# A decoder layer on eight cores: full and half-width projection tiles alternate, and the barrier ahead of the sparse stage goes

## What was changed

`stage_end` and its semaphore go; in its place single waits: the stores of the last query rows are waited for ahead of the score copy of the third block (whose tile overlaps the staging buffers), and SyncE, VectorE, ScalarE and TensorE each wait for the one event that they need. The last query transpose (number 31) moves from the end of `pe_q` to behind the second fill tile, into PSUM bank 6. `fill_plan` now deals full (bz) and half (km, vm) tiles in turn, tile by tile, from two weight slots at a time, where eight full tiles came first and then loads of two tiles alternated. `zslot` picks the bounce buffer by how many tiles have used one so far, in place of the parity of the tile's number. Not shown: the lines that drop the five calls of `stage_end` and its semaphore.

```diff
@@ -360,12 +359,6 @@
         return self.psum[:, b, :].bitcast(BF16)
 
 
-    def stage_end(self, e, k):
-        e.drain().then_inc(self.STAGE.sem, 1)
-        e.wait_ge(self.STAGE.sem, 5 * k)
-
-
-
     def pe_proj(self, e, name, drained, lhs, rhs, n=512, kc=16, bank=None):
 
         b, before = self.banks.take(name, drained, bank)
...
@@ -727,7 +720,6 @@
         for k in range(16):
             self.pe_fill(e, 0, k)
         self.pe_qtr(e, 30)
-        self.pe_qtr(e, 31)
 
     def pe_iw(self, e, f):
         b, before = self.banks.take(("iw", f), (self.DVE, "wsel", 4 * f + 3))
...
@@ -739,7 +731,7 @@
         m.then_inc(self.PE.mark("iw", f), 1)
 
     def pe_qtr(self, e, u):
-        b, before = self.banks.take(("q", "tr", u), (self.DVE, "q", "T", u) if u < 16 else (self.ACT, "q", "T", u))
+        b, before = self.banks.take(("q", "tr", u), (self.DVE, "q", "T", u) if u < 16 else (self.ACT, "q", "T", u), 6 if u == 31 else None)
         if before:
             e.wait_ge(*before[0].at(*before[1:]))
         e.wait_ge(*self.POOL.at("q", "rope", u))
...
@@ -749,7 +741,7 @@
         i.then_inc(self.PE.mark("q", "tr", u), 1)
 
     def act_q(self, e):
-        for u in range(34):
+        for u in range(33):
             if u < 32:
                 ch, i, qs = self.q_where(u)
                 ps = self.bank(self.banks.of(("q", "raw", u)))
...
@@ -909,12 +901,24 @@
 
     def fill_plan(self):
 
-        mixed = [("km", 0), ("bz", 4), ("vm", 0), ("bz", 5), ("km", 1), ("vm", 1), ("bz", 6), ("km", 2), ("vm", 2), ("bz", 7), ("km", 3), ("vm", 3)]
-        loads = [("bz", q) for q in range(4)] + mixed + [("au", q) for q in range(4)] + [("az", q) for q in range(4)] + [("gate", q) for q in range(8)]
-        return [(kind, (4 if kind in ("au", "az", "gate") else 2) * q + j, load) for load, (kind, q) in enumerate(loads) for j in range(4 if kind in ("au", "az", "gate") else 2)], loads
+        halves = [("km", 0), ("vm", 0), ("km", 1), ("vm", 1), ("km", 2), ("vm", 2), ("km", 3), ("vm", 3)]
+        loads = [x for q in range(8) for x in (("bz", q), halves[q])]
+        units = []
+        for q in range(0, 16, 2):
+            for j in range(2):
+                units += [("bz", q + j, q), (halves[q // 2][0], 2 * halves[q // 2][1] + j, q + 1)]
+        for kind, count in (("au", 4), ("az", 4), ("gate", 8)):
+            for q in range(count):
+                units += [(kind, 4 * q + j, len(loads)) for j in range(4)]
+                loads.append((kind, q))
+        return units, loads
+
+    def zslot(self, u):
+
+        return sum(self.fill_kind(v) not in ("bz", "au") for v in range(u)) % 2
 
     def dsa_order(self):
-        order, late, done, where = [], [("filled", 0, 0)], [16], [5]
+        order, late, done, where = [("filled", 0, 0)], [], [16], [5]
         self.fill_bank[0] = 7
 
         def fill(k):
...
@@ -990,7 +994,7 @@
                 step(*ticks)
 
         fill(16)
-        step()
+        step(("qtr", 31, 0))
         for i in self.ORDER:
             score(i)
             if self.pos(i) >= 2:
...
@@ -1077,10 +1081,8 @@
 
     def zr_user(self, u):
 
-        v = u - 2
-        while v >= 0 and self.fill_kind(v) in ("bz", "au"):
-            v -= 2
-        return v if v >= 0 else None
+        users = [v for v in range(u) if self.fill_kind(v) not in ("bz", "au")]
+        return users[-2] if len(users) >= 2 else None
 
     def act_fill(self, e, u):
         kind, (c, hs) = self.fill_kind(u), self.fill_where(u)
...
@@ -1091,9 +1093,9 @@
         elif kind == "au":
             e.activation(out=self.AT[:, c, hs], in_=b, func=AF.Gelu).then_inc(self.ACT.mark("filled", u), 1)
         else:
-            v, z = self.zr_user(u), self.zr[u % 2]
+            v, z = self.zr_user(u), self.zr[self.zslot(u)]
             if v is not None:
-                e.wait_ge(*(self.POOL.at("gated", v) if self.fill_kind(v) == "az" else self.GOUT[v % 2].at(v)))
+                e.wait_ge(*(self.POOL.at("gated", v) if self.fill_kind(v) == "az" else self.GOUT[self.zslot(v)].at(v)))
             if kind == "km":
                 e.activation(out=z.bitcast(F32), in_=b[:, 0:256], func=AF.Copy).then_inc(self.ACT.mark("filled", u), 1)
             elif kind == "vm":
...
@@ -1105,20 +1107,20 @@
         c, hs = self.fill_where(u)
         if self.fill_kind(u) == "az":
             e.wait_ge(*self.ACT.at("filled", u))
-            e.tensor_tensor(out=self.AT[:, c, hs], in0=self.AT[:, c, hs], in1=self.zr[u % 2], op=ALU.mult).then_inc(self.POOL.mark("gated", u), 1)
+            e.tensor_tensor(out=self.AT[:, c, hs], in0=self.AT[:, c, hs], in1=self.zr[self.zslot(u)], op=ALU.mult).then_inc(self.POOL.mark("gated", u), 1)
 
     def sp_fill(self, e, u):
-        kind, z = self.fill_kind(u), self.zr[u % 2]
+        kind, z = self.fill_kind(u), self.zr[self.zslot(u)]
         n = self.units[u][1]
         if kind in ("km", "vm", "gate"):
             e.wait_ge(*self.ACT.at("filled", u))
             if kind == "km":
-                e.dma_start(out=self.km_d[n], in_=z.bitcast(F32)).then_inc(self.GOUT[u % 2].mark(u), 16)
+                e.dma_start(out=self.km_d[n], in_=z.bitcast(F32)).then_inc(self.GOUT[self.zslot(u)].mark(u), 16)
             elif kind == "vm":
                 c = n // 2 * 256
-                e.dma_start(out=self.vm_d[n % 2][:, c:c + 256], in_=z[:, 0:256]).then_inc(self.GOUT[u % 2].mark(u), 16)
+                e.dma_start(out=self.vm_d[n % 2][:, c:c + 256], in_=z[:, 0:256]).then_inc(self.GOUT[self.zslot(u)].mark(u), 16)
             else:
-                e.dma_start(out=self.g_d[n], in_=z).then_inc(self.GOUT[u % 2].mark(u), 16)
+                e.dma_start(out=self.g_d[n], in_=z).then_inc(self.GOUT[self.zslot(u)].mark(u), 16)
 
 
 
...
@@ -1132,6 +1134,7 @@
         e.dma_start(out=self.qb[self.pos(q) % 2], in_=self.q_d[q].rearrange("p (c t) -> p c t", c=8)).then_inc(self.Q[self.pos(q) % 2].mark(q), 16)
 
     def sp_dsa(self, e):
+        e.wait_ge(*self.POOL.at("q", "rope", 31))
         for i in self.ORDER[:2]:
             self.sp_qb(e, i)
         for kind, i, n in self.dsa_order():
...
@@ -1144,7 +1147,7 @@
             elif kind == "filled":
                 self.sp_fill(e, i)
         for u in (self.NFILL - 2, self.NFILL - 1):
-            e.wait_ge(*self.GOUT[u % 2].at(u))
+            e.wait_ge(*self.GOUT[self.zslot(u)].at(u))
 
     def pe_prod(self, e, i, n):
         c, p = self.idx_steps(i)[n]
...
@@ -1205,6 +1208,9 @@
         two = self.ago(i, 2)
         if two is not None:
             e.wait_ge(*self.DVE.at("negm", two, (4 * (two + 1) + 7) // 8 - 1))
+        if self.pos(i) == 2 and c == 0:
+            for u in range(28, 32):
+                e.wait_ge(*self.SPILL[u % 4].at(u))
         e.wait_ge(*(self.PE.at("masked", i) if c == i else self.PE.at("wsum", i, 8 * c + 7)))
         e.activation(out=self.Sb[self.pos(i) % 2][:, c * 512:(c + 1) * 512], in_=self.bank(self.banks.of(("score", i, c))), func=AF.Copy).then_inc(self.ACT.mark("S", i, c), 1)
 
...
@@ -1338,7 +1345,10 @@
 
     def pe_dsa(self, e):
         for kind, i, n in self.dsa_order():
-            if kind == "prod0":
+            if kind == "qtr":
+                self.pe_qtr(e, i)
+                e.wait_ge(*self.ACT.at("k", "ikT", 7))
+            elif kind == "prod0":
                 e.wait_ge(*self.IQ[self.pos(i) % 2].at(i))
                 e.wait_ge(*self.DVE.at("wsel", NB - 1))
                 self.pe_prod(e, i, 0)
...
@@ -1357,8 +1367,11 @@
                 self.pe_otr(e, i, n)
 
     def act_dsa(self, e):
+        e.wait_ge(*self.DVE.at("wsel", NB - 1))
         for kind, i, n in self.dsa_order():
-            if kind == "idx":
+            if kind == "qtr":
+                self.act_qT(e, i)
+            elif kind == "idx":
                 self.act_relu(e, i, n)
             elif kind == "S":
                 self.act_score(e, i, n)
...
```

More of the change, by code:

```diff
@@ L116, in __init__ @@
         self.POOL = self.counter("pool_done")
-        self.STAGE = self.counter("stage_done")
         self.CONST = self.counter("const_in", 16)
@@ L1930, in tensor_program @@
         self.pe_q(e)
-        self.stage_end(e, 1)
         self.pe_dsa(e)
```

## The program it belongs to

```python
h = rms_norm(x, norm_gain)
proj = h @ w_in                                  # split into a_u, a_v, a_z, b_q, ..., b_z, i_q, ..., g_a, g_b, g_m
# sparse attention, per block of 128 queries
rel = relu(einsum('bthd,bsd->bths', iq, ik) * IDX_DIM ** -0.5)
score = einsum('bth,bths->bts', iw, rel)         # causal mask, then the 256 best keys of each query
y_b = attention(q, k, v, chosen keys) * silu(b_z)
# memory branch
kvm = rms_norm(mem, mem_norm_gain) @ w_mem_kv    # the "km" and "vm" tiles
y_m = attention(qm, km, vm) * silu(m_z)
y_a = silu(a_z) * gelu(a_u) * spatial_gate(a_v)
out = x + (sigmoid(g_a) * (y_a @ w_a) + sigmoid(g_b) * (y_b @ w_b) + sigmoid(g_m) * (y_m @ w_m)) @ w_out
```

## The kernel as it stood

| | |
|---|---|
| time, median of 3 runs | 1746.14 us |
| lowest of the 3 runs | 1745.31 us |
| profiled execution: time, span | 1752.76 us, 1751.2 us |
| spans of the 8 cores | 1731.0 to 1751.2 us |
| TensorE busy | 1645.7 us (94%) |
| VectorE, ScalarE, GpSimd busy | 51%, 51%, 22% |
| a full fill tile at full clock, start to next start | 338.01 to 341.46: 3.45 us |
| a half fill tile | 19 matmuls in 2.25 us, so 16 in 1.9 us |
| store of a km tile, in the chain of waits | 8.00 us at 423.16 |
| the stretch from 472 to 500 us | TensorE busy 27.82 us, clock 0.90, DMA share 0.83 |
| the stretch from 420 to 432 us | TensorE busy 8.76 us, clock 1.00, DMA share 1.20 |

### Its profile

How to read it: one execution, slowest core, us unless ns; L and a number is a source line. 1 busy time by engine, 2 the same in 40 slices (tenths; PEclk the granted TensorE clock), 3 DMA queues, 4 the chain that set the end, 5 groups by cost and what they waited for, 6 DMA issues and landing times.

```text
span 1751.2 us, 30652 instructions; the slowest of 8 cores (1731.0 to 1751.2 us)
## 1 busy us (share of the span) xinstructions
PE 1645.7 (94%) x9918; PEld 838.7 (48%) x10080; DVE 884.9 (51%) x1397; ACT 896.8 (51%) x1539; POOL 390.3 (22%) x526
## 2 busy tenths in 40 slices
PE   2999999898899999999999999999999999999999
PEld 1777744444443434444546554444444444444444
DVE  3788733258869495799999702234412111121121
ACT  3788633576687887878889764745210100101000
POOL 0244474411200022100100110025432221222100
PEclk9999999999899999999999999999999999999999
DMA  9655976679833233244130096335564356484572
GB/s 178 222 196 192 235 103 112 108 86 156 120 50 49 37 49 49 43 76 67 31 59 8 10 180 101 49 61 96 97 95 80 66 82 111 73 157 96 117 190 78
DMA packets 181608, 173.66 MB, mean 99 GB/s; under 512 B 24272, under 2 KB 166864, under 8 KB 176848
## 3 DMA queue, kind: packets, MB, share of 16 engines
q0 software_dynamic: 130416, 94.87, 38.7%
q1 hardware_dynamic: 46144, 67.36, 13.1%
q10 hardware_dynamic: 4896, 9.46, 1.5%
HBM read 248.17 MB, written 18.35 MB: 152 GB/s over the span
## 4 chain that ended last, share of the span: by engine, by line
PE 78%; DVE 8%; DMA 4%; ACT 4%; issue 4%; POOL 1%; DVEq 0%; ACTq 0%; POOLq 0%; SPq 0%
PE ps L375 45%; PE ps L1074 13%; DVE junkb L1245 4%; PE ps L1159 4%; PE ps L1285 3%; PE ps L1271 3%; PE ps L1269 3%; PE ps L1177 2%; DVE xs L608 2%; DMA wkv<-w_in 1%; PE ps L462 1%; DMA zr<-gate_rows 1%; DMA km_rows<-zr 1%; PE ps L1069 1%; ACT relu L1192 1%
## 5 line engine op out<-in xcount | busy, mean ns | idle before, releaser
L1245 DVE TENSOR_SCALAR_CACHE_REDUCE junkb<-S,bis 128x512 uint8<-128x512 f32 (+7 forms) x160 | 417.2, 2608 | 0.4 <-issue 0.4
L375 PE MATMUL ps<-hT,wl 128*128 128x512 bf16 x1510 | 343.7, 380 | 5.4 <-DVE accm L1879 3.9
L1192 ACT ACTIVATE relu<-ps 128x1024 bf16<-128x1024 f32 x288 | 279.1, 1021 | 81.3 <-PE ps L1159 80.9
L1074 PE MATMUL ps<-hT,wf 128*128 128x512 bf16 x1229 | 293.6, 383 | 14.4 <-issue 6.1
L375 PEld LDWEIGHTS ps<-hT,wl 128*128 128x128 bf16 x1536 | 150.2, 98 | 185.8 <-issue 6.9
L1852 ACT ACTIVATE sg<-ps 128x512 f32<-128x512 f32 x64 | 38.2, 597 | 333.3 <-PE ps L375 324.1
L1074 PEld LDWEIGHTS ps<-hT,wf 128*128 128x128 bf16 x1280 | 115.2, 98 | 159.4 <-issue 43.1
L1879 DVE TENSOR_TENSOR sg<-ps,sg 128x512 f32<-128x512 f32 x64 | 44.3, 692 | 287.0 <-PE ps L375 264.4
L1303 ACT ACTIVATE P<-ps 128x512 bf16<-128x512 f32 x288 | 163.7, 602 | 17.6 <-PE ps L1285 6.2
L1285 PEld LDWEIGHTS ps<-Vt,P 128*128 128x128 bf16 x1152 | 89.5, 100 | 66.5 <-issue 9.2
L375 PE MATMUL ps<-wq,hT 128*128 128x512 bf16 x498 | 113.7, 379 | 0.7
(11 more groups left out here) (209 smaller groups left out, 2012.5 us busy)
## 6 DMA issues: line engine op xcount, KB each, us to landing
x<-xall SPq DMA_DIRECT2D x32, 1024.0 KB, 5.1
wl<-w_in POOLq DMA_DIRECT2D x14, 2048.0 KB, 18.6
wf<-w_in POOLq DMA_DIRECT2D x24, 1024.0 KB, 9.7
wq<-w_in POOLq DMA_DIRECT2D x4, 2048.0 KB, 24.8
wf<-w_mkv POOLq DMA_DIRECT2D x8, 1024.0 KB, 17.3
wl<-w_out POOLq DMA_DIRECT2D x4, 2048.0 KB, 18.5
xo<-xown SPq DMA_DIRECT2D x32, 256.0 KB, 6.9
y<-ot ACTq DMA_DIRECT2D x32, 256.0 KB, 3.1
```

The lines of the kernel that those rows point to most:

```text
L375: i = e.matmul(self.bank(b)[:, 0:n], lhsT=lhs(k), rhs=rhs(k), start=(k == 0), stop=(k == kc - 1))
L1074: i = e.matmul(b, lhsT=w[:, k, wc:wc + 128], rhs=self.hT[:, k, hs], start=(k == 0), stop=(k == 15))
L1192: e.activation(out=self.relu_of(i, n), in_=self.psum[:, b0:b0 + 2, :], func=AF.Relu).then_inc(self.ACT.mark("relu", i, n), 1)
L1245: e.tensor_scalar(out=self.junkb[:, 0:nk], in0=Sv, scalar1=mid, scalar2=0.5 - TOPK, op0=ALU.is_ge, op1=ALU.add, accum_out=cnt).then_inc(DV ...
```

## A guess before measuring

TensorE, busy 94% of the span, was taken to bound the kernel, so only idle time and lower clock could go. 6 + 5.5 + 5.5 = 17 us, 14 after new waits, off 1746 gave 1732 us, range 1722 to 1744.

## On the chip

Faster: a run takes 1.2% less time than it did.

The changed kernel takes 1727.16 us (median of six runs) against 1746.8 us: a ratio of 0.9884, 95% interval 0.987 to 0.9898, about 20 us less. Some runs, here and in the experiments, were disturbed (the cores of one die or of both at a lower clock) and are left out of every ratio and of the runs that are listed singly, while the medians are of all runs; the four that are left of the changed kernel took 1725.03 to 1728.12 us.

The account below looks back on a forecast made before the run.

Parts of the forecast that it names:

- The sum: Whole kernel: waits removed from TensorE's path and lower clock behind them, 6 + 5.5 + 5.5 = 17 us.
- new waits: Where full and half tiles change, or for weights: small waits come back, leaving 14 of the 17 us.
- The barrier: Ahead of the index matmuls: 2.8 wait, 1.9 rope wait, 2.2 slow clock, about 7 us, less 1 for ScalarE: 6.
- The bounce buffer: ScalarE's key store wait holds TensorE 5.44 us, again 2.73 near 465 us: 4 + 1.5 and 3.5 + 2 us.
- three places: On TensorE's path: the barrier, the 5.44 us wait for P, and the same wait near 465 us; 17 us.
- The clock: Lower clock behind the three waits (0.56, 0.89, 0.90) goes with them: 2.2, 1.5 and 2 us.
- The strongest way to the other side: Interleaved weight loads arrive late: eight late by 3 us each eat the 17 us, leaving about 1753 us.

## Afterwards

### Why the prediction was right, and what it missed

The main cause of the 20 us is the removal of waits on TensorE's path, in three parts, and of the lower clock behind them. The measure of each part is the stretch from the first to the last projection tile of the sparse stage (mean of 8 cores), and TensorE's idle time in it. The ratio is that of the whole time to that of the kernel before, with its 95% interval.

| what was changed | stretch | of it idle | timed ratio |
|---|---|---|---|
| nothing | 668.1 us | 34.9 | 1 |
| only the bounce buffers, four in place of two | 657.5 us | 28.6 | 0.995 (0.9935 to 0.9966) |
| only the barrier, gone, and the last transpose moved | 660.1 us | 29.9 | 0.9963 (0.995 to 0.9976) |
| both | 650.9 us | 24.8 | 0.9916 (0.9884 to 0.9948) |
| both, and no Gelu or Sigmoid tile right before an Exp load | 647.1 us | 21.6 | 0.9873 (0.9854 to 0.9893) |
| the whole change | 645.6 us | 20.7 | 0.9884 (0.987 to 0.9898) |
| the whole change, but one buffer for all half tiles | 650.0 us | 23.9 | 0.9917 (0.9884 to 0.995) |
| the whole change, but a Gelu or Sigmoid tile right before an Exp load at two blocks | 650.3 us | 23.7 | 0.9905 (0.9883 to 0.9928) |

- **The sum was 17 us, less 3 for new waits: 1732 us.** The time was 1727.16, within the range of 1722 to 1744; the gain was 20 us where 14 were forecast.
- **The barrier, priced at 6 us.** Right in kind, and small by 2: with the barrier gone and the last query transpose moved behind the second tile, and nothing else, the stretch was 8.0 us shorter. The 2.8 us wait at the barrier, the 1.9 us of the wait for the last rotated query rows that the half tile covers, and the 2.2 of slow clock were read rightly. The 1 us taken off for ScalarE's table load and copies was too much: with only the barrier gone TensorE waited 1.00 us for the first relu, but it had waited 0.46 for it before. In the changed kernel ScalarE's load and Silu run from 339.29 to 341.19 us, beside the half tile, and hold TensorE for 0.17 us.
- **The bounce buffer, priced at 11 us in two places (5.5 and 5.5).** Right: with four buffers and nothing else, the stretch is 10.6 us shorter and the time 1736.63 us against 1746.58. TensorE's wait of 5.44 us became 0.90, less than the 1.5 that was left for it, and the clock behind it is 1.00 where it was 0.89. The reason given, that two full and two half tiles lie between two uses, is the true one. With one buffer for all half tiles, so one full and one half tile in the same count, the store was waited for again on all eight cores (5.7 us on ScalarE of the slowest). And in the kernel before, where two full tiles lay between, the wait was 0.60 us, and it was 5.06 and 4.86 at two of the three places where the half tiles followed each other at once.
- **The step that failed: that three places are all that lies on the path, and that 3 us of their worth come back.** It took the alternation for a spacing of the buffer's uses and nothing else. The number of tiles dealt to each block is rounded, and the new order rounds the other way at two blocks. So the first Gelu and the first Sigmoid tile no longer stand right before the Exp table load. Each of these two places had two table loads of 1.28 us within 2 us, and TensorE waited 2.3 and 2.4 us for P, which Exp writes; in the changed kernel it waits 0.9 and 1.1 us. Moving one tile at each place in the old order took 3.8 us off the stretch, and moving it back in the new order put 4.7 on. The two waits have 2.7 us of each, on every core; the rest is late weight loads, which differ from run to run, and the clock. The intervals of the times overlap in both comparisons, so this part rests on the traces. The rows for this stood in the trace of the kernel before: ScalarE's table loads at 499.47 and 501.38 us. The page "ScalarE: Activation LUTs" of the Trainium skill (Table sets: the hidden batching unit) says to batch activations by table set, and that gelu, sigmoid and exp are anchors of different sets while cheap functions are in every set; the traces agree, as the copies, relus and score copies stand beside an Exp without a load.
- **The clock, priced at 5.7 us (2.2, 1.5 and 2).** Right in kind, and small: TensorE's busy time in the stretch, with the same matmuls, fell from 633.3 to 624.9 us, so 8.4 us. No run took a wait away and kept the clock behind it, so each wait's price above includes its own share.
- **New waits, priced at 3 us.** They came, but small: late weight loads on two of eight cores, 3.8 us in all, where the kernel before had none, and 1.1 us more from the last projection tile to the end, where ScalarE waited 2.9 us or more for the store of a gate tile on six cores, and on one before. The strongest way to the other side, weight loads that come late because of the interleaving, was not seen at the size of 3 us for each of eight. It isn't the interleaving that brings them: the old order with the store waits removed had them on four of eight cores, up to 3.1 us, and one of 7.0 us with the tables mended as well, while all three kernels that still waited for stores (the one before, the one without its barrier, and the alternation with one buffer) had none on any core. So it looks as if the faster pace uncovers them; no kernel tried that by itself.

### What to carry to other kernels

Where a filler of another kind of work is dealt between steps, look at which filler ends right before a table switch: a filler that needs its own table there put a load on the path of the next stage (1.3 to 1.4 us at each of two places here), and moving it by one place cost nothing. A ring of bounce buffers is to be judged by the work that lies between two uses of one buffer against the slowest store (15.1 us against 14.0 in the changed kernel); here either more buffers or more work between uses took the waits away. When an edit changes an order, compare the two lists at every boundary before pricing only the part that it was made for.

### What the runs showed of the hardware

- The same wait of TensorE of 2.3 us was followed by a lower clock on one core and not on another of the same run: without the barrier, with four buffers and the old order, cores 2, 4 and 6 had this wait between 470 and 480 us and no late weight load, and the stretch from 480 to 500 us was granted 0.91 on core 4 and 1.00 on the other two. On core 4 matmuls of 512 columns start 0.22 us apart at 479 us and 0.43 us apart from 481 to 483 us, which is the level of 1.2 GHz.
- A store of a km tile (128 rows of 1 KB) took 3.2 us at best and 13.7 us at worst on the slowest core of the changed kernel, with a median of 7.8, and 2.8 to 13.7 us over all cores; from 340 to 465 us, where these stores lie, the DMA share was 1.10.
- An ACT_TABLE_LOAD takes 1.28 us, and the next activation starts within 0.02 us of its end (499.47 + 1.28 against 500.77). The page "ScalarE: Activation LUTs" of the Trainium skill (What ACT_TABLE_LOAD costs) has 1283 ns for the load, which agrees, and about 2.66 us for a switch with its drain; no such drain shows between the activations here.
